# Token mixer: forget gates with the weights stationary, attended values by feature, attention steps paced by columns

## The chip, the cores and the metric

The kernel runs on one core of one Trainium2 chip. The metric is the device time of one launch in microseconds. The kernel before takes 1370.56 us, the median of three runs (1369.49 to 1372.32).

## The reference

The program computes two transformer blocks in float32 for 256 tokens of width 1024 (the first block also has 16 meta tokens). The change touches the token mixer of the first block, cut here to its core: eight heads of "fox" attention with a forget gate, eight heads of sliding-window attention ("swa") with a sink, and two gated branches.

```python
def token_mixer(h, rel_bias_table, w_in, forget_bias, ...):
    proj = h @ w_in
    qa, ka, va, fa, qb, kb, vb, ga, gb = jnp.split(proj, idx, axis=-1)
    ...
    log_f = jax.nn.log_sigmoid(fa.astype(jnp.float32) + forget_bias.astype(jnp.float32))
    ...
    o_fox = fox_attention(qa, ka, va, log_f)
    o_swa = swa_attention(qb, kb, vb, swa_sinks, rel_bias_table)
    y = jax.nn.sigmoid(ga) * (o_fox @ w_branch_fox) + jax.nn.sigmoid(gb) * (o_swa @ w_branch_swa)
    return y @ w_out

def fox_attention(q, k, v, log_f):
    c_k = jnp.cumsum(log_f, axis=1).transpose(0, 2, 1)
    ...
        s = s + cqi[..., :, None] - c_k[:, :, None, :]
        ...
        pr = jax.nn.softmax(s, axis=-1)
        return jnp.einsum('bhqk,bkhd->bqhd', pr.astype(v.dtype), v)
```

In `swa_attention` the softmax has the sink's exponential added to its sum, and two heads of keys and values serve eight query heads.

## The kernel before

Every large matrix product is done in split precision: an operand is the sum of a rounded `hi` part and a rest `lo`, and three products (hi·hi, hi·lo, lo·hi) go into one PSUM bank. Weights come by DMA in pieces of 256 rows by 512 columns into 4 raw slots; ScalarE writes `hi` and VectorE writes `lo` into 6 split slots. Activations lie transposed in `x_t` (features on partitions) as hi and lo, in two tiles of 128 tokens and one of 16 meta tokens, and are the stationary operand of the mixer's products; the moving operand is the weights. A program in Python lists all work in one order, which each engine follows. Between products a `tick` counts down deferred work and advances "chores" by one step, every fifth time by two; the attention is such a chore, a pipeline over 16 pairs of heads (score, turn, weigh, and a meta part), so its steps lie between the products of the narrow key/value block, the query block and the four gate blocks. The branch products that follow read the attended values from `x_t`, which the gate products use until they end.

Of the kernel before, what the change touches and what calls it, by code (L numbers as in the profile page):

```python
# [16 lines left out]
P = 128  # L17
# [133 lines left out]
def plan(w):  # L151
# [52 lines left out]
    "forget": ("pe", "act"), "forget_log": ("dve",), "forget_sum": ("pe", "dve"), "minus_sums": (),  # L204
    "copy_heads": ("dve",), "values_by_head": ("pe", "dve"), "fox_bias": ("dve",),
    "sink_sum": ("act", "dve"),
    "fox_score": ("pe", "act", "dve", "pool"), "swa_score": ("pe", "act", "dve", "pool"), "weigh": ("pe",),
    "attended": ("dve",),
# [7 lines left out]
def two_blocks(nc, w, out):  # L216
# [55 lines left out]
    later, chores, ticks = deque(), deque(), [0]  # L272
# [10 lines left out]
    def tick():  # L283
        for item in later:
            item[0] -= 1
        while later and later[0][0] <= 0:
            later.popleft()[1]()
        ticks[0] += 1
        for _ in range(2 if ticks[0] % 5 == 0 else 1):
            if chores:  # L290
                chore()
# [90 lines left out]
    def products(blocks, x, epilogue, lead=SPLIT_SLOTS, tail=SPLIT_SLOTS, skew=0):  # L382
# [5 lines left out]
        def go(b, j, t):  # L388
# [23 lines left out]
            tick()  # L412
# [353 lines left out]
    def mixer_in(b, t, bank, mark):  # L766
# [38 lines left out]
        else:  # L805
# [4 lines left out]
            banks.give(bank, v)  # L810

# [3 lines left out]
    def forget_gates():  # L815
        f_bank, freed = banks.take()
        sums = [(f_bank[0:ROWS[t], t * HEADS:(t + 1) * HEADS], t) for t in ALL_TILES]
        fx, fl, fe = stat(3 * HEADS), stat(3 * HEADS), stat(3 * HEADS)
        item = add("forget", sums=sums, ready={(t, k): x_t.ready[t, k] for t in ALL_TILES for k in range(KC)},
                   weights=forget_w.on("dve"), bank_freed=freed, fx=fx, fl=fl, fe=fe, scales=dict(x_t.scale), bias=m_fb)  # L820
        banks.give(f_bank, ("forget_min", 3))

        def subtract():
            done = add("forget_log", fx=fx, fe=fe, ready=item.on("act"))
            for t in ALL_TILES:
                log_f_ready[t] = done.on("dve")
            defer(sum_log_f, 2)

        defer(subtract, 3)
# [35 lines left out]
    def score(kind, t, hd, bias, place, neg, total, meta):  # L865
# [5 lines left out]
        meta0 = FIRST_KEY[META] - SEEN_FROM[t]  # L871
        common = {"prob": pr[:, i, 0:keys], "freed": pr_freed, "neg": neg[:, hd:hd + 1], "total": total[:, hd:hd + 1],
                  "meta": meta[0][:, hd, :], "meta_prob": pr[:, i, meta0:meta0 + N_META], "meta_freed": meta[1]}
# [14 lines left out]
    def score_pair(kind, t, p, unit):  # L888
        pr, freed = prob.take()
        biases = [forget_bias(t, 2 * p + i) if kind == "fox" else None for i in range(2)]  # L890
        items = [score(kind, t, 2 * p + i, biases[i], (pr, freed), unit["neg"], unit["total"], unit["meta"])
                 for i in range(2)]
        if kind == "swa" and p == HEADS // 2 - 1:
            unit["summed"] = (add("sink_sum", neg=unit["neg"], part=stat(HEADS), extra=stat(HEADS), total=unit["total"],
                                  scored=items[1].on("act")).on("dve"),)
        unit["scored"] = items[1]
        return pr, items
# [4 lines left out]
    def turn_pair(pr, items, t):  # L902
# [6 lines left out]
                    (items[1].on("act"),), bank, freed, pt_freed)  # L909
        prob.give(pr, item.on("pe"), items[1].on("pool"))  # L910
# [11 lines left out]
    def weigh_pair(kind, t, p, pt, mark, unit):  # L922
        freed = ()
        if p == 0:
            unit["bank"], freed = banks.take()
        sums = []
        for i in range(2):
            hd = 2 * p + i
            g = hd if kind == "fox" else hd // (HEADS // SWA_KV)
            for j, (_, part) in enumerate(seen_tiles(t)):  # L930
                v = (va if kind == "fox" else vb)[:, part, g * HD:(g + 1) * HD]
                sums.append((unit["bank"][:, hd * HD:(hd + 1) * HD], pt[:, i * (t + 1) + j, :], v, p == i == j == 0, False))
# [3 lines left out]
    def weigh_meta(kind, t, pt, mark, unit):  # L936

        values = va_by_head if kind == "fox" else vb_by_head
        item = add("weigh", sums=[(unit["bank"][:, :], pt[:, :], values[:, :], False, True)],
                   ready=(mark, v_ready[kind, META]), bank_freed=())  # L940
        prob_meta_t.give(pt, item.on("pe"))
        c0 = 0 if kind == "fox" else FOX_W
        inv = stat(HEADS)
        v = add("attended", total=unit["total"], inv=inv, inv3=inv.unsqueeze(2).broadcast_to([P, HEADS, HD]),
                source=unit["bank"][:, :].rearrange("p (h d) -> p h d", d=HD),
                to=row[t][:, c0:c0 + FOX_W].rearrange("p (h d) -> p h d", d=HD),
                ready=(item.on("pe"), unit["scored"].on("act"), *unit["summed"]), freed=row_free[t]).on("dve")
        banks.give(unit["bank"], v)
        attended[kind, t] = v
        if gates_done:  # L950
            turn_kind(kind, t)

    attended, gates_done = {}, []

    def attend():

        units, scored, turned, metas = {}, {}, {}, {}
        for i in range(len(PAIRS) + 3):
            if i < len(PAIRS):
                kind, t, p = PAIRS[i]  # L960
                while len(fox_ready if kind == "fox" else swa_ready) < len(ALL_TILES) + len(TILES) or not sum_ready:
                    yield
            if i >= 3 and PAIRS[i - 3][2] == HEADS // 2 - 1:
                kind, t, p = PAIRS[i - 3]
                weigh_meta(kind, t, *metas.pop((kind, t)), units[kind, t])
            if 2 <= i < len(PAIRS) + 2:
                kind, t, p = PAIRS[i - 2]
                weigh_pair(kind, t, p, *turned.pop(i - 2), units[kind, t])
                if p == HEADS // 2 - 1:
                    metas[kind, t] = turn_meta(units[kind, t])  # L970
            if 1 <= i < len(PAIRS) + 1:
# [10 lines left out]
    def turn_kind(kind, t):  # L982
        half = 0 if kind == "fox" else 1
        item = turn_split(row[t][:, HALVES[half]], t, 4, x_t, 4 * half, attended.pop((kind, t)))
        row_free[t] = (item.on("pe"),)

    products(stages["mix_in"][:3], lambda b: (x_t, 0), mixer_in, tail=0)
    chores.append(attend())
    products(stages["mix_in"][3:] + stages["gates"], lambda b: (x_t, 0), mixer_in, lead=0, tail=0)
    for t in TILES:  # L990
        x_t.forget(t)
    gates_done.append(True)
    for kind, t in list(attended):
        turn_kind(kind, t)
# [383 lines left out]
    for name in ([f"raw{i}_loaded" for i in range(RAW_SLOTS)] + [f"gain{i}_loaded" for i in range(3)]  # L1378
# [4 lines left out]
                    "sinks_negated", "sinks_less_max", "spread_set", "branch_gated", "ln_mean",  # L1383
# [62 lines left out]
    def tensor_program(pe):  # L1446
# [39 lines left out]

# [52 lines left out]
        def mix_tokens(it):  # L1539
            on.wait_all(it.ready)  # L1540
            on.wait_all(it.bank_freed)
            for to, weights, values in it.sums:
# [4 lines left out]
                "forget": forget, "forget_sum": forget_sum, "fox_score": fox_score, "swa_score": swa_score,  # L1547
# [7 lines left out]
    def scalar_program(act):  # L1555
# [62 lines left out]
        def forget(it):  # L1618
# [8 lines left out]
            last.then_inc(signal["forget.act"], 1)  # L1627
# [58 lines left out]
        def norm_heads(it):  # L1686
# [6 lines left out]
                "forget_weights": forget_weights, "forget": forget, "fox_score": exponentials,  # L1693
                "swa_score": exponentials, "sink_sum": sink_sum,
# [9 lines left out]
    def vector_program(dve):  # L1704
# [109 lines left out]
        def forget(it):  # L1814
            on.wait_ge(signal["forget.pe"], 1)
            on.wait_all([it.bias])
            for o, t in it.sums:
# [183 lines left out]
        def norm_heads(it):  # L2001
# [16 lines left out]
                "forget_weights": forget_weights, "forget": forget, "forget_log": forget_log, "forget_sum": forget_sum,  # L2018
                "fox_score": fox_score, "swa_score": swa_score, "attended": attended, "branch": branch, "relu2": relu2,
# [9 lines left out]
    def gpsimd_program(pool):  # L2029
# [107 lines left out]
```

## Time and profile before

| what | before |
|---|---|
| median of three runs | 1370.56 us |
| profiled execution, its own time | 1373.74 us |
| profiled execution, span | 1371.6 us |
| mean granted TensorE clock, as a share of full speed | 0.973 |
| TensorE matmul busy | 1306.7 us, 95% of the span, 6436 instructions |
| VectorE busy | 776.2 us, 57%, 1138 instructions |
| ScalarE busy | 650.6 us, 47%, 1005 instructions |
| GpSimd busy | 64.7 us, 5%, 116 instructions |
| DMA | 219.42 MB, 160 GB/s on average |

In the profile's rows PE is the matmuls of TensorE, PEld its weight loads, DVE is VectorE, ACT ScalarE, POOL GpSimd, SPq the queue of SyncE. L1455 is line 1455 of the kernel. Matmuls overlap in the pipeline, so a duration of 0.39 us is not the distance to the next one; that is read from start times. "out<-in" names the tiles, and what stands in square brackets is the idle time of the engine before the instruction and what ended it. The mixer's part with attention and gates lies between about 275 and 450 us of the span.

### The profile page before, as it was taken

Reading aid. Unit: us, or ns where it says so; the run is one execution under the profiler, and the core shown is the slowest. Engines: PE = TensorE matmul, PEld = TensorE weight load, DVE = VectorE, ACT = ScalarE, POOL = GpSimd, SP = SyncE. Lnnn points to the kernel's source line nnn. Section 1 sums busy time; section 2 is a strip of 40 time slices with the busy share of each in tenths; the row PEclk is TensorE's granted clock in tenths of the full one; section 3 lists DMA queues with packets and bytes.
Section 4 is the critical chain, followed back from the end, with each engine's and each line's share of the span. In section 5 each row is a group of like instructions: output and inputs, shape, how many; then the busy total and the mean of one; then the engine's idle time right before and its main releaser. Section 6 shows DMA issues by size and latency. Waiting matters only on the chain.

```text
span 1371.6 us, 16540 instructions
## 1 busy us (share of the span) xinstructions
PE 1306.7 (95%) x6436; PEld 1055.0 (77%) x6436; DVE 776.2 (57%) x1138; ACT 650.6 (47%) x1005; POOL 64.7 (5%) x116
## 2 busy tenths in 40 slices
PE   6999999998999999999998999998899998999997
PEld 5999867676777788888787888886676677888875
DVE  5554442545655755545567665446766657655455
ACT  5444332435554554434565555445465445554443
POOL 2000000112100000000100000002000000000000
PEclk9999999988999999999999999999999989999998
DMA  8545442534333565456555554555552316536541
GB/s 273 185 155 153 166 154 92 159 101 131 108 109 137 186 198 184 146 177 200 177 194 184 199 175 168 188 193 156 188 175 84 107 53 201 185 134 220 189 159 57
DMA packets 112829, 219.42 MB, mean 160 GB/s; under 512 B 7282, under 2 KB 12418, under 8 KB 112624
## 3 DMA queue, kind: packets, MB, share of 16 engines
q1 hardware_dynamic: 111536, 215.67, 48.0%
q0 software_dynamic: 1216, 2.70, 1.1%
q8 instruction: 51, 0.84, 0.2%
q14 instruction: 26, 0.21, 0.1%
HBM read 217.26 MB, written 1.08 MB: 159 GB/s over the span
## 4 chain that ended last, share of the span: by engine, by line
PE 84%; DVE 7%; ACT 3%; issue 3%; DMA 2%; POOL 1%; DVEq 0%; SPq 0%; POOLq 0%; ACTq 0%
PE bank L1455 25%; PE bank L1456 25%; PE bank L1457 25%; PE bank L1466 3%; DVE weights_lo L1709 3%; ACT weights_hi L1561 2%; PE bank L1536 1%; DMA weights_raw<-in_ple_w_gate 1%; DVE h L1741 1%; DVE row L1727 1%; PE bank L1529 1%; PE bank L1526 1%; DMA w_s_rows<-in_a_w_s 1%; DVE temp L1737 0%; DMA h<-in_x 0%
## 5 line engine op out<-in xcount | busy, mean ns | idle before, releaser
L1709 DVE TENSOR_TENSOR weights_lo<-weights_raw,weights_hi 128x1024 fp32r<-128x1024 f32 (+1 forms) x396 | 470.6, 1197 | 407.3 <-ACT weights_hi L1561 405.8
L1561 ACT ACTIVATE weights_hi<-weights_raw 128x1024 fp32r<-128x1024 f32 (+1 forms) x396 | 409.1, 1037 | 429.3 <-PE bank L1457 379.0
L1455 PE MATMUL bank<-weights_hi,x_t_hi 128*128 128x512 f32 (+3 forms) x968 | 391.8, 405 | 19.3 <-DVE x_t_lo L1713 19.3
L1456 PE MATMUL bank<-weights_lo,x_t_hi 128*128 128x512 f32 (+3 forms) x968 | 382.1, 395 | 0.0
L1457 PE MATMUL bank<-weights_hi,x_t_lo 128*128 128x512 f32 (+3 forms) x968 | 380.9, 393 | 0.0
L1455 PEld LDWEIGHTS bank<-weights_hi,x_t_hi 128*128 128x128 f32 (+1 forms) x968 | 184.0, 190 | 68.1 <-issue 15.9
L1457 PEld LDWEIGHTS bank<-weights_hi,x_t_lo 128*128 128x128 f32 (+1 forms) x968 | 183.4, 189 | 43.1 <-issue 0.8
L1456 PEld LDWEIGHTS bank<-weights_lo,x_t_hi 128*128 128x128 f32 (+1 forms) x968 | 184.0, 190 | 38.0 <-issue 0.8
L1455 PE MATMUL bank<-x_t_hi,weights_hi 128*128 128x272 f32 x352 | 102.9, 292 | 2.0 <-DVE x_t_lo L1713 2.0
L1457 PE MATMUL bank<-x_t_hi,weights_lo 128*128 128x272 f32 x352 | 102.8, 292 | 0.0
L1456 PE MATMUL bank<-x_t_lo,weights_hi 128*128 128x272 f32 x352 | 102.2, 290 | 0.0
L1455 PE MATMUL bank<-weights_hi,mlp_hid_hi 128*128 128x512 f32 x256 | 101.7, 397 | 0.0
L1456 PE MATMUL bank<-weights_lo,mlp_hid_hi 128*128 128x512 f32 x256 | 101.2, 395 | 0.0
L1457 PE MATMUL bank<-weights_hi,mlp_hid_lo 128*128 128x512 f32 x256 | 101.2, 395 | 0.0
L1455 PE MATMUL bank<-weights_hi,ffn_hid_hi 128*128 128x512 f32 (+1 forms) x220 | 87.6, 398 | 0.8 <-DVE weights_lo L1709 0.8
L1457 PE MATMUL bank<-weights_hi,ffn_hid_lo 128*128 128x512 f32 (+1 forms) x220 | 87.3, 397 | 0.0
L1456 PE MATMUL bank<-weights_lo,ffn_hid_hi 128*128 128x512 f32 (+1 forms) x220 | 87.2, 396 | 0.0
L2060 POOL TENSOR_TENSOR stats<-stats,minus_half 128x1 f32<-128x1 f32 (+1 forms) x32 | 21.3, 665 | 1031.8 <-DVE stats L1722 1031.8
L1455 PEld LDWEIGHTS bank<-x_t_hi,weights_hi 128*128 128x128 f32 x352 | 67.2, 191 | 2.4 <-issue 2.4
L1456 PEld LDWEIGHTS bank<-x_t_lo,weights_hi 128*128 128x128 f32 x352 | 67.4, 192 | 0.0
L1457 PEld LDWEIGHTS bank<-x_t_hi,weights_lo 128*128 128x128 f32 x352 | 67.4, 191 | 0.0
L1457 PEld LDWEIGHTS bank<-weights_hi,mlp_hid_lo 128*128 128x128 f32 x256 | 48.1, 188 | 11.6
(264 smaller groups left out, 1218.5 us busy)
## 6 DMA issues: line engine op xcount, KB each, us to landing
weights_raw<-in_ffn_w_in SPq DMA_DIRECT2D x80, 512.0 KB, 3.7
weights_raw<-in_f_w_up SPq DMA_DIRECT2D x64, 512.0 KB, 3.7
weights_raw<-in_f_w_down SPq DMA_DIRECT2D x64, 512.0 KB, 4.4
weights_raw<-in_ffn_w_out SPq DMA_DIRECT2D x44, 512.0 KB, 4.5
weights_raw<-in_w_in SPq DMA_DIRECT2D x32, 512.0 KB, 3.6
weights_raw<-in_b_w_qkv SPq DMA_DIRECT2D x24, 512.0 KB, 4.3
weights_raw<-in_a_w_in SPq DMA_DIRECT2D x16, 512.0 KB, 4.7
weights_raw<-in_ple_w_gate SPq DMA_DIRECT2D x16, 512.0 KB, 4.5
```

The source lines that it names most:

```text
L1455: pe.matmul(it.to, sh, mh, start=it.first and i == 0, stop=False)
L1456: pe.matmul(it.to, sh, ml, start=False, stop=False)
L1457: last = pe.matmul(it.to, sl, mh, start=False, stop=it.last and end)
L1466: last = pe.transpose(to, rows, ident[0:n, 0:n])
L1526: pe.matmul(to0, q0, k0, start=True, stop=False)
L1529: pe.matmul(to1, q1, k1, start=True, stop=False)
L1536: last = pe.matmul(to, weights, values, start=first, stop=end)
L1561: act.activation(it.hi, it.source, ACT.Copy).then_inc(signal["split.act"], 1)
L1709: dve.tensor_tensor(it.lo, it.source, it.hi.bitcast(F32), ALU.subtract).then_inc(signal["split.dve"], 1)
L1727: dve.tensor_tensor(it.to, it.rows, it.gain, ALU.mult).then_inc(signal["rows.dve"], 1)
L1741: dve.scalar_tensor_tensor(out=it.to, in0=it.part, scalar=it.scale, in1=it.to, op0=ALU.mult, op1=ALU.add).then_inc(signal["add_normed.dve" ...
L2060: pool.tensor_tensor(it.to, it.m, it.half, ALU.pow).then_inc(signal["rsqrt.pool"], 1)
```

## The change

- The forget gates (8 columns of `w_in`) are computed with the weights stationary and all 272 tokens of `x_t` moving, into 8 partitions; VectorE copies them out, and three small transposes bring them back to tokens on partitions, where the rest goes on as before.
- Weighing has the values stationary (64 columns) and the turned probabilities moving (128 columns), so that the result has features on partitions. The probabilities are therefore normalised before they are turned, on VectorE, in a pipeline stage of its own between score and turn; the sum with the sink is taken by pair.
- ScalarE copies the attended values out of PSUM, and they are split from there into `x_t` without being turned, tile by tile as soon as the tile's last gate product is listed. The last four gate pieces go tile by tile (`tail=4`).
- `tick` takes a width: a product of fewer than 512 columns counts only by its share, in the mixer and elsewhere where `products` is used.

```diff
@@ -280,7 +280,12 @@
         except StopIteration:
             chores.popleft()
 
-    def tick():
+    def tick(width=COLS):
+
+        done[0] += width
+        if done[0] < COLS:
+            return
+        done[0] -= COLS
         for item in later:
             item[0] -= 1
         while later and later[0][0] <= 0:
...
@@ -409,7 +414,7 @@
                 release(item)
             if j == b.pieces - 1:
                 epilogue(b, t, held.pop((b, t)), item.on("pe"))
-            tick()
+            tick(b.n)
 
         if skew:
             for i in range(len(pieces) + skew):
...
@@ -808,16 +813,28 @@
                     ready=(mark, scaled)).on("dve")
             gate_ready[t, i] = v
             banks.give(bank, v)
+            if i == 3:
+                gates_finished(t)
 
     forget_w = add("forget_weights", ready=(m_fa,))
     log_f_ready = {}
 
     def forget_gates():
+
+        bank, freed = banks.take()
+        tmp, tmp_freed = temps.take()
+        product = add("forget", to=bank[0:HEADS, 0:KEYS], ready=[m for k in range(KC) for t in ALL_TILES for m in x_t.ready[t, k]],
+                      weights=forget_w.on("dve"), bank_freed=freed, kept=tmp[0:HEADS, 0:KEYS], freed=tmp_freed)
+        banks.give(bank, product.on("dve"))
+        for t in ALL_TILES:
+            x_t.free[t] = (product.on("pe"),)
         f_bank, freed = banks.take()
-        sums = [(f_bank[0:ROWS[t], t * HEADS:(t + 1) * HEADS], t) for t in ALL_TILES]
+        sums = [(f_bank[0:ROWS[t], t * HEADS:(t + 1) * HEADS], tmp[0:HEADS, FIRST_TOKEN[t]:FIRST_TOKEN[t] + ROWS[t]], t)
+                for t in ALL_TILES]
         fx, fl, fe = stat(3 * HEADS), stat(3 * HEADS), stat(3 * HEADS)
-        item = add("forget", sums=sums, ready={(t, k): x_t.ready[t, k] for t in ALL_TILES for k in range(KC)},
-                   weights=forget_w.on("dve"), bank_freed=freed, fx=fx, fl=fl, fe=fe, scales=dict(x_t.scale), bias=m_fb)
+        item = add("forget_rows", sums=sums, ready=(product.on("dve"),), bank_freed=freed, fx=fx, fl=fl, fe=fe,
+                   scales=dict(x_t.scale), bias=m_fb)
+        temps.give(tmp, item.on("pe"))
         banks.give(f_bank, ("forget_min", 3))
 
         def subtract():
...
@@ -885,29 +900,42 @@
         banks.give(bank, item.on("dve"))
         return item
 
-    def score_pair(kind, t, p, unit):
+    def score_pair(kind, t, p):
         pr, freed = prob.take()
         biases = [forget_bias(t, 2 * p + i) if kind == "fox" else None for i in range(2)]
-        items = [score(kind, t, 2 * p + i, biases[i], (pr, freed), unit["neg"], unit["total"], unit["meta"])
-                 for i in range(2)]
-        if kind == "swa" and p == HEADS // 2 - 1:
-            unit["summed"] = (add("sink_sum", neg=unit["neg"], part=stat(HEADS), extra=stat(HEADS), total=unit["total"],
-                                  scored=items[1].on("act")).on("dve"),)
-        unit["scored"] = items[1]
-        return pr, items
+        neg, total = stat(2), stat(2)
+        items = [score(kind, t, 2 * p + i, biases[i], (pr, freed), neg, total) for i in range(2)]
+        extra = None
+        if kind == "swa":
+            extra = add("sink_sum", neg=neg, sinks=sinks[:, 2 * p:2 * p + 2], part=stat(2), to=stat(2),
+                        scored=items[1].on("dve"))
+        return pr, total, items[1].on("act"), extra
+
+    def normalise_pair(kind, t, p, scored, unit):
+
+        pr, total, mark, extra = scored
+        keys = KEYS - SEEN_FROM[t]
+        meta0 = FIRST_KEY[META] - SEEN_FROM[t]
+        meta, meta_freed = unit["meta"]
+        item = add("normalise", total=total, inv=stat(2), extra=None if extra is None else extra.to,
+                   ready=(mark,) if extra is None else (mark, extra.on("act")),
+                   probs=[pr[:, i, 0:keys] for i in range(2)], meta=meta[:, 2 * p:2 * p + 2, :],
+                   meta_prob=pr[:, :, meta0:meta0 + N_META], meta_freed=meta_freed)
+        unit["scored"] = item
+        return pr, item
 
     def seen_tiles(t):
         return [(FIRST_KEY[part] - SEEN_FROM[t], part) for part in range(t + 1)]
 
-    def turn_pair(pr, items, t):
+    def turn_pair(pr, normed, t):
         bank, freed = banks.take()
         pt, pt_freed = prob_t.take()
         n = 2 * (t + 1)
         sources = [pr[:, i, k0:k0 + P] for i in range(2) for k0, _ in seen_tiles(t)]
         item = lift([(bank[:, j * P:(j + 1) * P], source) for j, source in enumerate(sources)],
                     [(pt[:, 0:n, :], bank[:, 0:n * P].rearrange("p (k n) -> p k n", n=P), 1.0)],
-                    (items[1].on("act"),), bank, freed, pt_freed)
-        prob.give(pr, item.on("pe"), items[1].on("pool"))
+                    (normed.on("dve"),), bank, freed, pt_freed)
+        prob.give(pr, item.on("pe"), normed.on("pool"))
         return pt, item.on("act")
 
     def turn_meta(unit):
...
@@ -923,75 +951,83 @@
         freed = ()
         if p == 0:
             unit["bank"], freed = banks.take()
+        to = unit["bank"][:, p * P:(p + 1) * P]
         sums = []
-        for i in range(2):
-            hd = 2 * p + i
-            g = hd if kind == "fox" else hd // (HEADS // SWA_KV)
-            for j, (_, part) in enumerate(seen_tiles(t)):
+        for j, (_, part) in enumerate(seen_tiles(t)):
+            for i in range(2):
+                hd = 2 * p + i
+                g = hd if kind == "fox" else hd // (HEADS // SWA_KV)
                 v = (va if kind == "fox" else vb)[:, part, g * HD:(g + 1) * HD]
-                sums.append((unit["bank"][:, hd * HD:(hd + 1) * HD], pt[:, i * (t + 1) + j, :], v, p == i == j == 0, False))
+                sums.append((to[HD * i:HD * (i + 1), :], v, pt[:, i * (t + 1) + j, :], p == j == 0, False))
         item = add("weigh", sums=sums, ready=(mark, *[v_ready[kind, part] for part in range(t + 1)]), bank_freed=freed)
         prob_t.give(pt, item.on("pe"))
 
     def weigh_meta(kind, t, pt, mark, unit):
 
         values = va_by_head if kind == "fox" else vb_by_head
-        item = add("weigh", sums=[(unit["bank"][:, :], pt[:, :], values[:, :], False, True)],
+        item = add("weigh", sums=[(unit["bank"][:, p * P:(p + 1) * P], values[:, p * P:(p + 1) * P], pt[:, :], False,
+                                   p == HEADS // 2 - 1) for p in range(HEADS // 2)],
                    ready=(mark, v_ready[kind, META]), bank_freed=())
         prob_meta_t.give(pt, item.on("pe"))
-        c0 = 0 if kind == "fox" else FOX_W
-        inv = stat(HEADS)
-        v = add("attended", total=unit["total"], inv=inv, inv3=inv.unsqueeze(2).broadcast_to([P, HEADS, HD]),
-                source=unit["bank"][:, :].rearrange("p (h d) -> p h d", d=HD),
-                to=row[t][:, c0:c0 + FOX_W].rearrange("p (h d) -> p h d", d=HD),
-                ready=(item.on("pe"), unit["scored"].on("act"), *unit["summed"]), freed=row_free[t]).on("dve")
-        banks.give(unit["bank"], v)
-        attended[kind, t] = v
-        if gates_done:
-            turn_kind(kind, t)
-
-    attended, gates_done = {}, []
+        kept = row[t][:, 0:FOX_W] if kind == "fox" else row[t][:, FOX_W:D]
+        a = add("attended", to=kept, source=unit["bank"][:, :], ready=(item.on("pe"),), freed=row_free[t]).on("act")
+        banks.give(unit["bank"], a)
+        attended[kind, t] = (kept, a)
+        if gates_done[t]:
+            split_attended(kind, t)
+
+    def split_attended(kind, t):
+
+        kept, mark = attended.pop((kind, t))
+        k0, c0 = (0 if kind == "fox" else 4), FIRST_TOKEN[t]
+        item = add("attended_split", got=kept.rearrange("p (c n) -> p c n", n=P), hi=x_t.hi[:, k0:k0 + 4, c0:c0 + P],
+                   lo=x_t.lo[:, k0:k0 + 4, c0:c0 + P], ready=(mark,), operand_freed=x_t.free[t])
+        for k in range(k0, k0 + 4):
+            x_t.ready[t, k] = (item.on("dve"),)
+        row_free[t] = (item.on("act"), item.on("dve"))
+
+    def gates_finished(t):
+        gates_done[t] = True
+        x_t.forget(t)
+        for kind, tile in list(attended):
+            if tile == t:
+                split_attended(kind, t)
+
+    attended, gates_done = {}, {t: False for t in TILES}
 
     def attend():
 
-        units, scored, turned, metas = {}, {}, {}, {}
-        for i in range(len(PAIRS) + 3):
-            if i < len(PAIRS):
-                kind, t, p = PAIRS[i]
-                while len(fox_ready if kind == "fox" else swa_ready) < len(ALL_TILES) + len(TILES) or not sum_ready:
+        units, scored, normed, turned, metas = {}, {}, {}, {}, {}
+        n = len(PAIRS)
+        for i in range(n + 4):
+            if i < n:
+                while len(fox_ready if PAIRS[i][0] == "fox" else swa_ready) < len(ALL_TILES) + len(TILES) or not sum_ready:
                     yield
-            if i >= 3 and PAIRS[i - 3][2] == HEADS // 2 - 1:
+            if i >= 4 and PAIRS[i - 4][2] == HEADS // 2 - 1:
+                kind, t, p = PAIRS[i - 4]
+                weigh_meta(kind, t, *metas.pop((kind, t)), units[kind, t])
+            if 3 <= i < n + 3:
                 kind, t, p = PAIRS[i - 3]
-                weigh_meta(kind, t, *metas.pop((kind, t)), units[kind, t])
-            if 2 <= i < len(PAIRS) + 2:
-                kind, t, p = PAIRS[i - 2]
-                weigh_pair(kind, t, p, *turned.pop(i - 2), units[kind, t])
+                weigh_pair(kind, t, p, *turned.pop(i - 3), units[kind, t])
                 if p == HEADS // 2 - 1:
                     metas[kind, t] = turn_meta(units[kind, t])
-            if 1 <= i < len(PAIRS) + 1:
-                turned[i - 1] = turn_pair(*scored.pop(i - 1), PAIRS[i - 1][1])
-            if i < len(PAIRS):
+            if 2 <= i < n + 2:
+                turned[i - 2] = turn_pair(*normed.pop(i - 2), PAIRS[i - 2][1])
+            if 1 <= i < n + 1:
+                kind, t, p = PAIRS[i - 1]
+                normed[i - 1] = normalise_pair(kind, t, p, scored.pop(i - 1), units[kind, t])
+            if i < n:
                 kind, t, p = PAIRS[i]
                 if p == 0:
-                    units[kind, t] = {"neg": stat(HEADS), "total": stat(HEADS), "meta": prob_meta.take(), "summed": ()}
-                scored[i] = score_pair(kind, t, p, units[kind, t])
-            if i < len(PAIRS) + 2:
+                    units[kind, t] = {"meta": prob_meta.take()}
+                scored[i] = score_pair(kind, t, p)
+            if i < n + 3:
                 for _ in range(2):
                     yield
 
-    def turn_kind(kind, t):
-        half = 0 if kind == "fox" else 1
-        item = turn_split(row[t][:, HALVES[half]], t, 4, x_t, 4 * half, attended.pop((kind, t)))
-        row_free[t] = (item.on("pe"),)
-
     products(stages["mix_in"][:3], lambda b: (x_t, 0), mixer_in, tail=0)
     chores.append(attend())
-    products(stages["mix_in"][3:] + stages["gates"], lambda b: (x_t, 0), mixer_in, lead=0, tail=0)
-    for t in TILES:
-        x_t.forget(t)
-    gates_done.append(True)
-    for kind, t in list(attended):
-        turn_kind(kind, t)
+    products(stages["mix_in"][3:] + stages["gates"], lambda b: (x_t, 0), mixer_in, lead=0, tail=4)
 
     y_ready = {}
 
...
@@ -1474,15 +1510,20 @@
         def forget(it):
             on.wait_all(it.bank_freed)
             on.wait_all([it.weights])
-            for o, t in it.sums:
-                n, c0 = ROWS[t], FIRST_TOKEN[t]
-                for k in range(KC):
-                    xh, xl = x_t.hi[:, k, c0:c0 + n], x_t.lo[:, k, c0:c0 + n]
-                    on.wait_all(it.ready[t, k])
-                    pe.matmul(o, xh, fa_hi[:, k, :], start=k == 0, stop=False)
-                    pe.matmul(o, xh, fa_lo[:, k, :], start=False, stop=False)
-                    last = pe.matmul(o, xl, fa_hi[:, k, :], start=False, stop=k == KC - 1)
+            on.wait_all(it.ready)
+            for k in range(KC):
+                xh, xl = x_t.hi[:, k, :], x_t.lo[:, k, :]
+                pe.matmul(it.to, fa_hi[:, k, :], xh, start=k == 0, stop=False)
+                pe.matmul(it.to, fa_hi[:, k, :], xl, start=False, stop=False)
+                last = pe.matmul(it.to, fa_lo[:, k, :], xh, start=False, stop=k == KC - 1)
             last.then_inc(signal["forget.pe"], 1)
+
+        def forget_rows(it):
+            on.wait_all(it.ready)
+            on.wait_all(it.bank_freed)
+            for o, f, _ in it.sums:
+                last = pe.transpose(o, f, ident[0:HEADS, 0:HEADS])
+            last.then_inc(signal["forget_rows.pe"], 1)
 
         def forget_sum(it):
             on.wait_ge(signal["masks.pool"], 1)
...
@@ -1632,8 +1673,18 @@
                 signal[f"{it.kind}.act"], 1)
 
         def sink_sum(it):
-            on.wait_ge(signal["sinks_less_max"], it.n + 1)
-            act.activation(it.extra, it.part, ACT.Exp).then_inc(signal["sink_sum.act"], 1)
+            on.wait_ge(signal["sink_sum.dve"], it.n + 1)
+            act.activation(it.to, it.part, ACT.Exp).then_inc(signal["sink_sum.act"], 1)
+
+        def attended(it):
+            on.wait_all(it.ready)
+            on.wait_all(it.freed)
+            act.activation(it.to, it.source, ACT.Copy).then_inc(signal["attended.act"], 1)
+
+        def attended_split(it):
+            on.wait_all(it.ready)
+            on.wait_all(it.operand_freed)
+            act.activation(it.hi, it.got, ACT.Copy).then_inc(signal["attended_split.act"], 1)
 
         def branch(it):
             on.wait_all([it.gate_ready])
...
@@ -1813,8 +1864,13 @@
 
         def forget(it):
             on.wait_ge(signal["forget.pe"], 1)
+            on.wait_all(it.freed)
+            dve.tensor_copy(it.kept, it.to).then_inc(signal["forget.dve"], 1)
+
+        def forget_rows(it):
+            on.wait_ge(signal["forget_rows.pe"], 1)
             on.wait_all([it.bias])
-            for o, t in it.sums:
+            for o, _, t in it.sums:
                 n, s = ROWS[t], slice(t * HEADS, (t + 1) * HEADS)
                 rx, scaled = it.scales[t]
                 on.wait_all([scaled])
...
@@ -1862,16 +1918,22 @@
 
         def sink_sum(it):
             on.wait_all([it.scored])
-            dve.tensor_tensor(it.part, sinks[:, :], it.neg, ALU.add).then_inc(signal["sinks_less_max"], 1)
-            on.wait_ge(signal["sink_sum.act"], it.n + 1)
-            dve.tensor_tensor(it.total, it.total, it.extra, ALU.add).then_inc(signal["sink_sum.dve"], 1)
-
-        def attended(it):
-            on.wait_all(it.ready)
+            dve.tensor_tensor(it.part, it.sinks, it.neg, ALU.add).then_inc(signal["sink_sum.dve"], 1)
+
+        def normalise(it):
+            on.wait_all(it.ready)
+            if it.extra is not None:
+                on.step(dve.tensor_tensor(it.total, it.total, it.extra, ALU.add))
+                on.settle()
             on.step(dve.reciprocal(it.inv, it.total))
             on.settle()
-            on.wait_all(it.freed)
-            dve.tensor_tensor(it.to, it.source, it.inv3, ALU.mult).then_inc(signal["attended.dve"], 1)
+            for i, weights in enumerate(it.probs):
+                last = dve.tensor_scalar(weights, weights, it.inv[:, i:i + 1], None, ALU.mult)
+            last.then_inc(signal["normalise.dve"], 1)
+
+        def attended_split(it):
+            on.wait_ge(signal["attended_split.act"], it.n + 1)
+            dve.tensor_tensor(it.lo, it.got, it.hi.bitcast(F32), ALU.subtract).then_inc(signal["attended_split.dve"], 1)
 
         def branch(it):
             on.wait_all(it.ready)
...
@@ -2071,13 +2134,13 @@
             on.wait_ge(signal["norm_heads_read"], it.n + 1)
             pool.tensor_tensor(it.r, it.m, it.half, ALU.pow).then_inc(signal["norm_heads.pool"], 1)
 
-        def keep_meta(it):
+        def normalise(it):
             on.wait_all(it.meta_freed)
-            on.wait_ge(signal[f"{it.kind}.act"], it.n + 1)
-            pool.tensor_copy(it.meta, it.meta_prob).then_inc(signal[f"{it.kind}.pool"], 1)
+            on.wait_ge(signal["normalise.dve"], it.n + 1)
+            pool.tensor_copy(it.meta, it.meta_prob).then_inc(signal["normalise.pool"], 1)
 
         work = {"identity": identity, "masks": masks, "table_ones": table_ones, "fetch": fetch, "rsqrt": rsqrt,
-                "fox_score": keep_meta, "swa_score": keep_meta,
+                "normalise": normalise,
                 "head_scale": head_scale, "layer_norm": layer_norm, "norm_heads": norm_heads}
         for it in order.items:
             if it.kind in work:
```

## Rows read from the trace of the kernel before

**Rows 1.** Timeline from the gates to the branch: start us, us, instruction, [idle before <-releaser].

```profile
421.69 0.39 PE L1455 MATMUL bank<-weights_hi,x_t_hi 128*128 128x512 f32 x1
421.93 0.39 PE L1456 MATMUL bank<-weights_lo,x_t_hi 128*128 128x512 f32 x1
...
422.38 1.91 PE L1466 MATMUL bank<-identity,row 128*128 128x128 f32 x16
...
425.53 2.48 DVE L1713 TENSOR_TENSOR x_t_lo<-bank,x_t_hi 128x512 fp32r<-128x512 f32 x4
...
426.36 0.47 PE L1455 MATMUL bank<-weights_hi,x_t_hi 128*128 128x512 f32 x1 [2.07 <-DVE x_t_lo L1713]
```

**Rows 2.** One source line, a forget product: ns min/median/max, first and last start, forms.

```profile
L1482 PE MATMUL bank<-w_fa_hi,x_t_hi x24: 167/252/354, 275.8 to 283.6; 128*128 128x8 f32 x16, 128*16 128x8 f32 x8
```

**Rows 3.** Lines by form, PE, 260 to 380 us: busy us, mean ns, idle before <-releaser.

```profile
L1466 PE MATMUL bank<-identity,prob 128*128 128x128 f32 x30 | 5.8, 299 | 2.5 <-ACT prob L1631 2.5
...
L1466 PE MATMUL bank<-identity,temp 128*128 128x128 f32 x28 | 4.8, 291 | 2.4 <-DVE temp L1789 2.4
```

More of the change, by code:

```diff
@@ L203 @@
     "head_scale": ("act", "pool"), "head_rows": ("dve",), "forget_weights": ("act", "dve"),
-    "forget": ("pe", "act"), "forget_log": ("dve",), "forget_sum": ("pe", "dve"), "minus_sums": (),
+    "forget": ("pe", "dve"), "forget_rows": ("pe", "act"), "forget_log": ("dve",), "forget_sum": ("pe", "dve"), "minus_sums": (),
     "copy_heads": ("dve",), "values_by_head": ("pe", "dve"), "fox_bias": ("dve",),
-    "sink_sum": ("act", "dve"),
-    "fox_score": ("pe", "act", "dve", "pool"), "swa_score": ("pe", "act", "dve", "pool"), "weigh": ("pe",),
-    "attended": ("dve",),
+    "sink_sum": ("act", "dve"), "normalise": ("dve", "pool"),
+    "fox_score": ("pe", "act", "dve"), "swa_score": ("pe", "act", "dve"), "weigh": ("pe",),
+    "attended": ("act",), "attended_split": ("act", "dve"),
     "branch": ("act", "dve"), "relu2": ("act", "dve"), "ple_gate": ("act", "dve"), "ple_gated": ("dve",),
@@ L271, in two_blocks @@
     row_free = {t: () for t in ALL_TILES}
-    later, chores, ticks = deque(), deque(), [0]
+    later, chores, ticks, done = deque(), deque(), [0], [0]
     def defer(fn, units=3):
@@ L863, in forget_bias, with score @@
         return bias
-    def score(kind, t, hd, bias, place, neg, total, meta):
+    def score(kind, t, hd, bias, place, neg, total):
         keys = KEYS - SEEN_FROM[t]
@@ L870, in score @@
         pr, pr_freed = place
-        meta0 = FIRST_KEY[META] - SEEN_FROM[t]
-        common = {"prob": pr[:, i, 0:keys], "freed": pr_freed, "neg": neg[:, hd:hd + 1], "total": total[:, hd:hd + 1],
-                  "meta": meta[0][:, hd, :], "meta_prob": pr[:, i, meta0:meta0 + N_META], "meta_freed": meta[1]}
+        common = {"prob": pr[:, i, 0:keys], "freed": pr_freed, "neg": neg[:, i:i + 1], "total": total[:, i:i + 1]}
         bank, freed = banks.take()
@@ L1382, in two_blocks @@
                  + ["up_times_gate", "head_mean", "head_read", "forget_min", "forget_stored", "forget_loaded",
-                    "sinks_negated", "sinks_less_max", "spread_set", "branch_gated", "ln_mean",
+                    "sinks_negated", "spread_set", "branch_gated", "ln_mean",
                     "ln_variance", "lambda_sums", "lambda_exp", "lambda_set", "angles_set", "diff_half", "diff_neg",
@@ L1546, in tensor_program @@
         work = {"product": product, "turn": turns, "lift": turns, "ws_turn": turns, "bias_rows": bias_rows,
-                "forget": forget, "forget_sum": forget_sum, "fox_score": fox_score, "swa_score": swa_score,
+                "forget": forget, "forget_rows": forget_rows, "forget_sum": forget_sum, "fox_score": fox_score, "swa_score": swa_score,
                 "values_by_head": values_by_head, "diff_score": diff_score, "weigh": weigh, "mix_tokens": mix_tokens}
@@ L1616, in forget_weights @@
             act.activation(fa_hi[:, :, :], fa_raw[:, :, :], ACT.Copy).then_inc(signal["forget_weights.act"], 1)
-        def forget(it):
+        def forget_rows(it):
             for i, t in enumerate(ALL_TILES):
@@ L1626, in forget @@
                 last = act.activation(it.fe[0:n, s], it.fe[0:n, s], ACT.Ln, bias=1.0)
-            last.then_inc(signal["forget.act"], 1)
+            last.then_inc(signal["forget_rows.act"], 1)
         def exponentials(it):
@@ L1692, in scalar_program @@
                 "gated_up": gated_up, "glu_gate": glu_gate, "region": region, "keep": keep, "head_scale": head_scale,
-                "forget_weights": forget_weights, "forget": forget, "fox_score": exponentials,
-                "swa_score": exponentials, "sink_sum": sink_sum,
+                "forget_weights": forget_weights, "forget_rows": forget_rows, "fox_score": exponentials,
+                "swa_score": exponentials, "sink_sum": sink_sum, "attended": attended, "attended_split": attended_split,
                 "branch": branch, "relu2": relu2, "ple_gate": ple_gate, "gelu": gelu, "layer_norm": layer_norm,
@@ L1815, in forget, with forget_rows @@
             on.wait_ge(signal["forget.pe"], 1)
+            on.wait_all(it.freed)
+            dve.tensor_copy(it.kept, it.to).then_inc(signal["forget.dve"], 1)
+        def forget_rows(it):
+            on.wait_ge(signal["forget_rows.pe"], 1)
             on.wait_all([it.bias])
-            for o, t in it.sums:
+            for o, _, t in it.sums:
                 n, s = ROWS[t], slice(t * HEADS, (t + 1) * HEADS)
@@ L2017, in vector_program @@
                 "values_by_head": values_by_head, "fox_bias": fox_bias, "sink_sum": sink_sum,
-                "forget_weights": forget_weights, "forget": forget, "forget_log": forget_log, "forget_sum": forget_sum,
-                "fox_score": fox_score, "swa_score": swa_score, "attended": attended, "branch": branch, "relu2": relu2,
+                "forget_weights": forget_weights, "forget": forget, "forget_rows": forget_rows,
+                "forget_log": forget_log, "forget_sum": forget_sum,
+                "fox_score": fox_score, "swa_score": swa_score, "normalise": normalise, "attended_split": attended_split, "branch": branch, "relu2": relu2,
                 "ple_gate": ple_gate, "ple_gated": ple_gated, "ws_turn": ws_turn, "layer_norm": layer_norm,
```

## The prediction

> Around the mixer TensorE sets the end: products follow one another at about 0.23 us for 512 columns [rows 1], so what counts is TensorE's own time removed and the stretches in which it waits. Three terms carry the sum.
>
> First, the seam between the last gates product and the first branch product. There TensorE turns the attended values (16 transposes, 1.91 us), ScalarE and VectorE split them, and the next product starts only at 426.36, although the transposes began at 422.38 [rows 1]. That is about 4 us. With heads already by feature the transposes vanish; with the last four gates pieces ordered tile by tile, tile 0 is split while tile 1 still multiplies. I expect 3.5 to 4 us back.
>
> Second, the forget gates: 72 products of only 8 columns, each with a new stationary, take from 275.8 to about 284 [rows 2], some 8 us. Afterwards there are 24 of 272 columns, about 0.12 us each by the pace of [rows 1] (an estimate), 3 us, and three small transposes. But these wait at once for VectorE's copy, which may queue behind a split: 1 to 2 us of new idle time. Net 3 to 4 us.
>
> Third, the pacing. Narrow key and value products count half, so fewer attention steps crowd in there; the waits for turned probabilities and for query rows were 2.5 and 2.4 us [rows 3]. I give this 2.5 us. Weighing with swapped operands does the same arithmetic: zero.
>
> Against it stand about 10 us more VectorE work (scaling 32 rows of weights by the reciprocal sums instead of four evictions); the added pipeline stage should hide it.
>
> Sum: about 9.5 us less, 1361 us, range 1355 to 1367. The strongest way to lose: VectorE's normalising and the forget copy queue behind splits, so TensorE waits on each attention step (16 times 0.7 us, and 4 us at the gates) and the gains are overrun, giving about 1376 us. Chances: faster 0.87, the same 0.09, slower 0.04.

## The result, and the profile after

The changed kernel takes 1365.38 us (median of 14 runs, 1360.35 to 1368.2) against 1372.57 us for the kernel before, measured beside it (14 runs, 1366.39 to 1383.4). The ratio is 0.9943, with a 95% interval of 0.992 to 0.9966: faster by 0.34 to 0.8%.

| what | after |
|---|---|
| profiled execution, its own time | 1365.06 us |
| profiled execution, span | 1363.3 us |
| mean granted TensorE clock | 0.977 |
| TensorE matmul busy | 1296.2 us, 95%, 6399 instructions |
| VectorE busy | 785.0 us, 58%, 1191 instructions |
| ScalarE busy | 652.0 us, 48%, 1015 instructions |

The single runs scatter by more than the change is worth, and much of that lies behind the mixer: from the first product of the second feed-forward part to the end, six profiled kernels of this study with the mixer's program changed took between 890.8 and 900.1 us, the kernel before 895.7. So the mixer is read by distances between TensorE instructions of one trace: A, the product that spreads the meta values, just ahead of the forget gates; B, the first large product after the forget gates; C, the last gates product; D, the first branch product; E, the first product of the mixer's output matrix. Even these distances are not exact: ahead of A the changed kernel and three of its variants below run the same program, and from the first weight product (near 18.4 us) to A they took between 256.09 and 256.83 us. So differences of 0.7 us and less between single traces are not told apart.

| us | A to B | B to C | C to D | D to E | A to E |
|---|---|---|---|---|---|
| before | 274.79 to 283.66: 8.87 | to 422.15: 138.49 | to 426.36: 4.21 | to 450.77: 24.41 | 175.98 |
| after | 274.54 to 279.47: 4.93 | to 419.96: 140.49 | to 420.20: 0.24 | to 444.53: 24.33 | 169.99 |

The mixer is shorter by 5.99 us. The seam from C to D closed; this answers to [rows 1]. The timeline of the kernel after, gates to branch (start us, us, instruction, idle before):

```profile
414.90 1.15 ACT L1687 ACTIVATE x_t_hi<-row 128x512 fp32r<-128x512 f32 x2 [4.50 <-PE bank L1493]
...
419.96 0.39 PE L1493 MATMUL bank<-weights_hi,x_t_lo 128*128 128x512 f32 x1
420.20 0.40 PE L1491 MATMUL bank<-weights_hi,x_t_hi 128*128 128x512 f32 x1
```

Tile 0 is split at 414.90, while TensorE still multiplies tile 1, and the first branch product follows the last gates product at the usual distance of 0.24 us, with no idle time in brackets.

The forget gates, after; this answers to [rows 2]. The timeline of TensorE over them:

```profile
275.56 0.29 PE L1516 MATMUL bank<-x_t_hi,w_fa_hi 128*8 128x272 f32 x1
275.69 0.28 PE L1517 MATMUL bank<-x_t_lo,w_fa_hi 128*8 128x272 f32 x1
...
278.42 0.29 PE L1518 MATMUL bank<-x_t_hi,w_fa_lo 128*8 128x272 f32 x1
279.23 0.31 PE L1525 MATMUL bank<-identity,temp 8*128 8x8 f32 x3 [0.52 <-DVE temp L1868]
279.47 0.41 PE L1491 MATMUL bank<-weights_hi,x_t_hi 128*16 128x512 f32 x1
```

The 24 products are 0.125 us apart, and the wait for VectorE's copy is 0.52 us.

The granted clock is what the sum had left out. Busy time by stretches, the kernel before (stretch, length, PE busy and matmuls, granted clock, DMA share, GB/s):

```profile
276.00:279.00 3.00, 3.00 (x29) 1.00 0.86 258
279.00:282.00 3.00, 3.00 (x17) 0.53 0.11 38
282.00:285.00 3.00, 3.00 (x34) 0.50 0.00 0
285.00:288.00 3.00, 3.00 (x9) 0.50 0.00 0
288.00:291.00 3.00, 3.00 (x12) 0.76 0.07 14
```

The same view of the kernel after:

```profile
276.00:279.00 3.00, 2.71 (x22) 1.00 0.82 248
279.00:282.00 3.00, 2.77 (x14) 1.00 0.01 3
282.00:285.00 3.00, 3.00 (x14) 1.00 0.00 0
285.00:288.00 3.00, 3.00 (x17) 1.00 0.39 98
288.00:291.00 3.00, 3.00 (x17) 0.82 0.55 165
```

Before, TensorE ran its 8-column products from 275.8 us on, and from 279 us it was granted half speed, the level of 1.2 GHz, though the page calls it fully busy. The timeline of the kernel before shows what that costs:

```profile
276.17 0.25 PE L1482 MATMUL bank<-w_fa_hi,x_t_hi 128*128 128x8 f32 x1
276.28 0.25 PE L1483 MATMUL bank<-w_fa_lo,x_t_hi 128*128 128x8 f32 x1
...
281.10 0.35 PE L1482 MATMUL bank<-w_fa_hi,x_t_hi 128*128 128x8 f32 x1
281.31 0.35 PE L1483 MATMUL bank<-w_fa_lo,x_t_hi 128*128 128x8 f32 x1
...
287.03 0.63 PE L1457 MATMUL bank<-weights_hi,x_t_lo 128*128 128x512 f32 x1
287.46 0.63 PE L1455 MATMUL bank<-weights_hi,x_t_hi 128*128 128x512 f32 x1
```

The forget products went from 0.11 us apart to 0.21, and the large products behind them were 0.43 us apart instead of 0.23, until 289. A later and shorter fall stands in both kernels (before 0.88 and 0.55 from 294 to 300 us, after 0.82 and 0.61 from 288 to 294), so it makes no difference between them.

The waits of [rows 3], after (lines by form, PE, 255 to 480 us: busy us, mean ns, idle before and its releaser):

```profile
L1502 PE MATMUL bank<-identity,prob 128*128 128x128 f32 x48 | 9.1, 301 | 6.5 <-DVE prob L1931 6.5
...
L1502 PE MATMUL bank<-identity,temp 128*128 128x128 f32 x28 | 4.4, 272 | 0.0
```

The wait for the query rows went from 2.4 us to none, but the wait for the probabilities grew from 2.5 to 6.5 us, and it now ends with VectorE's normalising (line 1931). Near the old place two other waits stand, 1.21 us before a score and 1.33 us before a product that spreads meta values, where the kernel before had one of 0.78. All waits of TensorE from 300 to 402 us come to 9.5 us, against 5.6 before (length, then PE busy, granted clock, DMA share, GB/s):

```profile
300.00:402.00 102.00, 92.49 (x526) 0.95 0.36 112
```

The chain of work of the kernel after shows one attention step, 4.5 us long (start us, us, what):

```profile
329.47 0.09 DVE stats L1928
...
329.79 0.29 DVE prob L1931
330.08 0.35 DVE fox_bias L1901 x2
...
330.55 0.30 DVE prob L1908
...
331.22 0.58 ACT prob L1672 x3
331.80 0.95 ACT weights_hi L1602
...
332.78 1.22 DVE weights_lo L1760
334.00 0.09 DVE stats L1928
```

Reciprocal, scaling, bias, score, exponential, the split of a weight piece on both engines, and the next reciprocal: this step is a ring through VectorE and ScalarE in which TensorE sets nothing. The longest wait comes a little later; the timeline of TensorE has it:

```profile
344.53 0.33 PE L1502 MATMUL bank<-identity,prob_meta 128*128 128x128 f32 x1
348.36 1.11 PE L1502 MATMUL bank<-identity,prob 128*128 128x128 f32 x4 [3.50 <-DVE prob L1931]
```

The clock by stretches around it shows half speed behind the wait:

```profile
345.00:348.00 3.00, 0.00 (x0) 0.99 0.60 175
348.00:351.00 3.00, 2.64 (x9) 0.50 0.00 0
351.00:354.00 3.00, 3.00 (x8) 0.50 0.02 5
```

### The profile page after: what moved, and what is told of

It is laid out like the page before. It is cut to its first block, busy times and chain, and to the rows that moved or that the text cites. A ratio compares the mean times of both kernels' runs of the same rounds, so it can differ in the third digit from the quotient of the medians.

```text
span 1363.3 us, 16513 instructions
## 1 busy us (share of the span) xinstructions
PE 1296.2 (95%) x6399; PEld 1040.2 (76%) x6399; DVE 785.0 (58%) x1191; ACT 652.0 (48%) x1015; POOL 64.8 (5%) x100
## 4 chain that ended last, share of the span: by engine, by line
PE 80%; DVE 9%; ACT 4%; issue 3%; DMA 2%; POOL 1%; DVEq 0%; SPq 0%; POOLq 0%; ACTq 0%
PE bank L1491 25%; PE bank L1493 24%; PE bank L1492 24%; DVE weights_lo L1760 3%; PE bank L1502 3%; ACT weights_hi L1602 2%; DMA weights_raw<-in_ple_w_gate 1%; DVE h L1792 1%; PE bank L1577 1%; DVE row L1778 1%; ACT prob L1672 1%; DMA w_s_rows<-in_a_w_s 1%; ACT squares L1621 1%; PE bank L1570 1%; DVE temp L1788 0%
```

## The experiments

Each is a change to one kernel; what is compared is the distance A to E (before 175.98 us, after 169.99) in its trace, and its timed ratio to the kernel before, with its 95% interval.

### The new forget gates alone

The kernel before, with the forget hunks of the diff and nothing else:

```diff
-            for o, t in it.sums:
-                n, c0 = ROWS[t], FIRST_TOKEN[t]
...
-                    pe.matmul(o, xh, fa_hi[:, k, :], start=k == 0, stop=False)
...
+                pe.matmul(it.to, fa_hi[:, k, :], xh, start=k == 0, stop=False)
...
+        def forget_rows(it):
```

> The kernel before with the new forget gates alone (weights stationary, 272 tokens moving, the copy and the three small transposes); attention, seam and pacing as before. Theory: the old 72 products of 8 columns cost more than TensorE's time for them, since the granted clock fell to 0.53 and 0.50 from 279 to 288 us; without them the clock stays at 1.00 there, and this part alone gives about 6.5 us (4.2 by the products themselves, the rest by the products behind them at full clock): first mix-out product near 444.3 us instead of 450.77, time about 1366 against 1372 of before. Rival: the fall of the clock has another cause and comes all the same; then about 4 us.

Timed: 1366.0 us, ratio 0.9967 (0.9934 to 1.0001). Its timeline at A and E:

```profile
274.16 1.09 PE L1524 MATMUL bank<-temp,meta_to_its_copies 16*128 16x512 f32 x2 [0.48 <-ACT temp L1622]
...
443.64 0.47 PE L1465 MATMUL bank<-weights_hi,x_t_hi 128*128 128x512 f32 x1 [1.07 <-DVE x_t_lo L1728]
```

And the clock by stretches:

```profile
279.00:282.00 3.00, 3.00 (x16) 1.00 0.00 0
282.00:285.00 3.00, 3.00 (x15) 1.00 0.00 0
285.00:288.00 3.00, 3.00 (x21) 1.00 0.52 111
```

A to E is 169.48 us, 6.50 less than before: the forget gates alone give all that the whole change gives in the mixer. The times agree (1372.36 us for the kernel before beside it), but their interval just reaches 1, so it is the trace that shows it. The clock stayed at 1.00 where it had fallen, so the rival falls.

### Steps not paced by columns

```diff
-            tick(b.n)
+            tick()
```

> The changed kernel with every product counted as a full step again, whatever its width; all else as changed. Theory (normalising in VectorE's queue costs the attention stretch 4 to 5 us): the pacing matters little, first mix-out product within 1.5 us of the changed kernel's 444.53 us. Rival (postponing the steps past the narrow products cost it): first mix-out product near 440 us, time 4 us lower. By the prediction (pacing gains 2.5 us): near 447 us, time 2.5 us higher.

Timed: 1366.12 us, ratio 0.9958 (0.9931 to 0.9984). Its timeline at A and E:

```profile
274.52 1.09 PE L1550 MATMUL bank<-temp,meta_to_its_copies 16*128 16x512 f32 x2 [0.48 <-ACT temp L1648]
...
443.97 0.47 PE L1491 MATMUL bank<-weights_hi,x_t_hi 128*128 128x512 f32 x1 [1.06 <-DVE x_t_lo L1764]
```

A to E is 169.45 us, 0.54 less than with the pacing, a difference that single traces do not tell apart. The pacing neither gains 2.5 us nor costs 4. Without it TensorE idles 2.4 us before the probabilities and again 1.91 and 0.49 us before the query rows, so the pacing moves the waits. From 300 to 402 us:

```profile
300.00:402.00 102.00, 95.15 (x528) 0.93 0.37 114
```

All waits there come to 6.9 us instead of 9.5, but the mean clock is lower, 0.93 instead of 0.95: about 2 us of full speed over 102 us, an estimate, which nearly takes back what the waits gave.

### No normalising

The kernel leaves out VectorE's division by the softmax sums; the turn takes the exponentials as ScalarE wrote them.

```diff
...
-            on.step(dve.reciprocal(it.inv, it.total))
-            on.settle()
-            for i, weights in enumerate(it.probs):
-                last = dve.tensor_scalar(weights, weights, it.inv[:, i:i + 1], None, ALU.mult)
-            last.then_inc(signal["normalise.dve"], 1)
...
-                    (normed.on("dve"),), bank, freed, pt_freed)
+                    normed.ready, bank, freed, pt_freed)
```

> The changed kernel with the division by the softmax sum left out: VectorE has no normalising instruction, and the turn of the probabilities waits for ScalarE's exponentials alone. Theory: TensorE's idle time before the turned probabilities (6.5 us in the changed kernel) falls under 1.5 us, and the first mix-out product starts near 440 us instead of 444.53; time 4 to 5 us lower. Rival (pacing, or the swapped weighing, costs the stretch its 4.5 us): within 1 us of the changed kernel.

Timed: 1358.89 us, ratio 0.9898 (0.9865 to 0.9931). Its timeline at A and E:

```profile
274.77 1.09 PE L1550 MATMUL bank<-temp,meta_to_its_copies 16*128 16x512 f32 x2 [0.48 <-ACT temp L1648]
...
440.50 0.47 PE L1491 MATMUL bank<-weights_hi,x_t_hi 128*128 128x512 f32 x1 [1.05 <-DVE x_t_lo L1764]
```

The wait for the probabilities (lines by form, as above):

```profile
L1502 PE MATMUL bank<-identity,prob 128*128 128x128 f32 x48 | 8.5, 287 | 1.8 <-DVE temp L1837 1.8
```

The same stretch as above:

```profile
300.00:402.00 102.00, 95.73 (x549) 0.97 0.38 121
```

A to E is 165.73 us, 4.26 less than after: normalising, or the wait for it, costs the stretch nearly all that it lost. The idle time before the probabilities fell to 1.8 us, a little above the 1.5 expected, and what ends it is a head norm on VectorE (line 1837). All waits from 300 to 402 us come to 6.3 us, and the clock is 0.97.

### Normalising aside

VectorE does the same work at the same place of its queue, but writes it to a spare tile; the turn takes the undivided probabilities as soon as ScalarE has them. Their buffer is given back only when VectorE has read it.

```diff
-                last = dve.tensor_scalar(weights, weights, it.inv[:, i:i + 1], None, ALU.mult)
+                last = dve.tensor_scalar(spare[:, i, 0:weights.shape[1]], weights, it.inv[:, i:i + 1], None, ALU.mult)
...
-                    (normed.on("dve"),), bank, freed, pt_freed)
+                    normed.ready, bank, freed, pt_freed)
```

> The changed kernel with VectorE's normalising done as before in the same place of its queue, but into a spare tile that nobody reads, so the probabilities are turned undivided and the turn waits for ScalarE's exponentials alone. Theory (the cost is the place in the queue on the path to the turn, behind the head norm's wait for GpSimd): like the run without normalising, first mix-out product near 440 to 441 us. Rival (the cost is VectorE's extra work, some 10 us of it): like the changed kernel, near 444.5 us.

Timed: 1367.99 us, ratio 0.9948 (0.9914 to 0.9981). Its timeline at A and E:

```profile
274.96 1.09 PE L1551 MATMUL bank<-temp,meta_to_its_copies 16*128 16x512 f32 x2 [0.48 <-ACT temp L1649]
...
444.72 0.47 PE L1492 MATMUL bank<-weights_hi,x_t_hi 128*128 128x512 f32 x1 [1.06 <-DVE x_t_lo L1765]
```

A to E is 169.76 us, 0.23 less than after and 4.03 more than without the work. My theory falls: taking the division off the path to the turn does not bring the time back, and VectorE's extra work costs about as much when nobody waits for its result. Part of the wait moves elsewhere, to the scores and the weighing, as the timeline shows:

```profile
328.93 0.44 PE L1578 MATMUL bank<-prob_t,va 128*64 128x128 f32 x4 [1.50 <-ACT prob_t L1615]
...
331.32 0.84 PE L1556 MATMUL bank<-ka_t,qa_t 64*128 64x144 f32 x2 [1.14 <-DVE stats L1909]
```

And the same stretch as above:

```profile
300.00:402.00 102.00, 94.23 (x527) 0.93 0.36 113
```

The waits come to 7.8 us, 1.7 less than after, while the clock is 0.93 against 0.95, about 2 us of full speed (an estimate). The two cancel, so it is not shown that the dependency by itself costs nothing.

### Scores ahead of normalising

A second theory was that normalising costs because it stands ahead of the next scores in VectorE's queue.

```diff
-            if 1 <= i < n + 1:
-                kind, t, p = PAIRS[i - 1]
-                normed[i - 1] = normalise_pair(kind, t, p, scored.pop(i - 1), units[kind, t])
...
                 scored[i] = score_pair(kind, t, p)
+            if 1 <= i < n + 1:
+                kind, t, p = PAIRS[i - 1]
+                normed[i - 1] = normalise_pair(kind, t, p, scored.pop(i - 1), units[kind, t])
```

> The changed kernel with one thing reordered: in each attention step the next pair is scored first and the pair before it normalised after that, so that in VectorE's queue normalising no longer stands ahead of the next bias, score and exponentials; same work, same ring of buffers. Theory (the cost is that normalising lengthens VectorE's serial ring of one step by standing ahead of the scores): most of the 4.2 us come back, first mix-out product near 441 us instead of 444.53. Rival (VectorE's time as such, wherever it stands, lengthens the ring, since weight splits and head norms wait behind it just the same): between 443.5 and 445.5 us.

Timed: 1364.68 us, ratio 0.9935 (0.9906 to 0.9964). Its timeline at A and E:

```profile
275.35 1.09 PE L1550 MATMUL bank<-temp,meta_to_its_copies 16*128 16x512 f32 x2 [0.48 <-ACT temp L1648]
...
444.52 0.47 PE L1491 MATMUL bank<-weights_hi,x_t_hi 128*128 128x512 f32 x1 [1.06 <-DVE x_t_lo L1764]
```

A to E is 169.17 us, 0.82 less than after, little more than single traces differ by themselves. The order is worth a fifth of the 4.26 us at most; the rest stays, as the rival said.

## Why the prediction was right, and where its terms were wrong

The forecast was 1361 us (1355 to 1367), faster; the changed kernel measured 1365.38 us against 1372.57, ratio 0.9943 (0.992 to 0.9966). Direction and range held. But of the 9.5 us that were expected, 7.2 came in the time and 5.99 in the mixer, and three terms missed by 2.5 us and more: the forget gates gave 3 us more than forecast, the pacing gave nothing instead of 2.5, and normalising cost 4.3 instead of nothing. That the time still lay within the range is luck in part: without the 3 us that the forecast did not see it would have been about 1368 us, an estimate, and outside.

**Main cause.** The mixer became 5.99 us shorter (175.98 to 169.99 us from just ahead of the forget gates to the first product of the output matrix). This is the sum of three things: forget gates with weights stationary, 6.50 us saved (put alone into the kernel before, they shorten the same stretch to 169.48 us); the seam from gates to branch, 3.97 us saved (4.21 to 0.24 us between the two products); and 4.48 us lost in the attention between, which is what these two leave of 5.99. With VectorE's normalising instructions left out, 4.26 us of that loss are gone (165.73 us).

**The seam: right.** 3.5 to 4 us were expected from dropping the transposes and ordering the last gate pieces by tile, and 3.97 came. Which of the two parts did how much was not tried.

**The forget gates: the mechanism was right, the size too small.** The forecast set 3 us for the new products against 8 for the old ones, and 1 to 2 us for the wait on VectorE's copy: net 3 to 4. The wait was 0.52 us. More important, the 8 us and what follows were read without the clock. In the kernel before, the granted clock fell to 0.53 and then 0.50 (1.2 GHz) from 279 to 288 us, after TensorE had run 8-column products since 275.8; in the changed kernel, and with the new forget gates alone, it was 1.00 there. At the spacing before the fall, 48 products of 0.11 us and 24 products of the small meta tile (0.64 us in all at half clock, so 0.32) would have taken about 5.6 us, an estimate, and the new form with its wait and transposes takes 3.91 (275.56 to 279.47). So about 1.7 us are TensorE's own work. The other 4.8 are the clock: about 2.2 within the old products (7.85 us taken) and 2.6 on the large products behind them (0.43 us apart instead of 0.23). The Trainium skill, "TensorE: Matmul & The Clock Gate", section "LDWEIGHTS (loading the stationary operand)", says that loading takes time by the columns of the stationary operand; its formula gives about 107 ns for 128 columns, an estimate. The 0.11 us between the old 8-column products at full clock agrees; at half clock they were 0.21 us apart, and the formula has no term for the clock.

**The pacing: wrong.** Counting narrow products by width was to save 2.5 us. With every product counted as a full step again the mixer took 169.45 us, 0.54 less, which single traces do not tell from nothing (over 256 us of the same program four traces differ by up to 0.7 us). The pacing moves waits instead of removing them: with it TensorE waits 0 us for the query rows and 6.5 us for the probabilities, without it 2.4 and 2.4 us (the kernel before: 2.4 and 2.5). All waits from 300 to 402 us are 2.7 us longer with it, but the clock is higher there (0.95 against 0.93), and the mixer as a whole takes as long.

**Weighing at no cost: not settled.** With normalising left out the stretch is 0.22 us from what forget gates and seam alone would give (4.48 less 4.26). But this is a balance of several terms and not a zero: the eight weighing products of one pair of heads took 0.84 us before (start to start, 366.06 to 366.90) and 0.59 after (362.12 to 362.71), two to three microseconds over all 96 by estimate. The swapped products were not run by themselves.

**Normalising hidden by an extra stage: wrong, the step that failed.** The forecast saw 10 us more VectorE work and held that a pipeline stage would hide it; it named no row for that. The sum of the new instructions is 13.1 us (32 of 0.326 and 16 of 0.164, medians), and they cost 4.26 us. Among the ways to lose, the forecast did name normalising that makes TensorE wait on each attention step, at 16 times 0.7 us; less than half of that came. That the result is needed late does not explain the cost: with the same instructions writing to a tile that nobody reads, and the turn free to start without them, the mixer still took 169.76 us against 169.99; with the next scores put ahead of them, 169.17. So VectorE's time costs about 4 us (169.76 against 165.73) even where nobody waits for its result. How it costs is in part argued: in the one attention step read from the chain of waits (329 to 334 us) the work goes round a ring through VectorE and ScalarE, 4.5 us long, and TensorE has too little other work beside it; a longer ring is a longer stretch.

The Trainium skill, "TensorE: Matmul & The Clock Gate", section "Architectural detail: the array is 16× 32×32, not 1× 128×128", says that VectorE's queue is strictly first in, first out. The trace agrees: the longest wait, 3.50 us before 348.36, ended when normalising ran at 347.48, behind a head norm (the scaling of queries and keys, head by head) that had waited on GpSimd until 346.15.

The clock has a share in these 4 us. From 300 to 402 us TensorE waits 9.5 us in the changed kernel and 6.3 without normalising, 3.2 less; the mean clock there is 0.95 and 0.97, about 2 us of full speed, an estimate. With normalising done aside the waits are 7.8 us, so freeing the turn did shorten them by 1.7, but the clock was 0.93 and took that back. Whether the dependency costs something where the clock does not fall therefore stays open. So do the 2 us by which the profiled execution is shorter behind the mixer: that part varied by 9.3 us between the profiled kernels.

## What to carry to other kernels

When a matrix has few output columns, make it the stationary operand: the saving is the weight loads, and, where TensorE's granted clock falls over such a run of tiny products, also the slow products behind it, so read the clock by stretches before pricing it. Extra work on an engine that is half idle on average is not free where that engine closes a ring of short steps; price it in that stretch, and test by doing the work aside before blaming the dependency. Read waits and granted clock together: here shorter waits came twice with a lower clock, and the time stayed the same. When two terms nearly cancel, one part alone can be worth the whole: here the forget gates alone gave 6.50 us of the mixer and everything together 5.99.

## What was unexpected of the hardware

TensorE counted as fully busy (3.00 of 3.00 us) while its granted clock fell from 1.00 to 0.50, during a run of 8-column products: the busy share does not tell whether the clock will hold. After a wait of 3.50 us with no product at all, the clock was still 0.99 in the waiting stretch and 0.50 in the two stretches of 3 us behind it, so the price of a wait came after it. With a stationary operand of 16 columns instead of 128 the old 8-column products were only about 0.027 us apart (24 in 0.64 us), against 0.21 just before at the same low clock.
